# Seven state stores moved from the middle of the weight stream to behind its last load

### What is the reference?

```python
def trunk_layer(x, pos0, chunk, C0, n0, m0, buf0, ...):
    hn = rmsnorm(x, g_mix)
    proj = jnp.einsum('btd,dc->btc', hn, w_in)            # q, k, v, o, gates, u
    h_cell, C1, n1, m1 = mlstm_chunkwise(q, k, v, gates[..., :H], gates[..., H:], C0, n0, m0, chunk)
    h_m = head_rmsnorm(h_cell, g_head) * o
    u_ext = jnp.concatenate([buf0, u], axis=1)
    p = multiscale_pool(u_ext, pos0).reshape(Bx, T, N_POOL_GROUPS, POOL_GROUP_DIM)
    p = jnp.einsum('btgc,gcd->btgd', p, w_pool).reshape(Bx, T, POOL_WIDTH) * pool_scale
    mix = jnp.concatenate([h_m, p], axis=-1)
    x = x + jnp.einsum('btc,cd->btd', mix, w_out)
    h2 = rmsnorm(x, g_ffn)
    a, bu = h2 @ w_gate, h2 @ w_up                        # 1024 -> 2816
    x = x + jnp.einsum('btf,fd->btd', jax.nn.silu(a) * bu, w_down)
    return x, C1, n1, m1, u_ext[:, -POOL_BUF:]
...
y = rmsnorm(x, g_final)      # returned with the states C, n, m and the pooling rows
```

### What was edited?

The loop over the remaining 55 weight chunks, with the load of `g_tok`, now stands ahead of the seven stores and their waits.

```diff
             for j in range(J_MORE, J_POOL + NSLOT):
                 load_chunk(j)
 
+            for j in range(J_POOL + NSLOT, NCH):
+                if j == NCH - FFN_CHUNKS:
+                    sp.wait_ge(*at("h_turned"))
+                    sp.dma_start(g_tok[:], g_row_d).then_inc(g_tok_in, 16)
+                load_chunk(j)
             sp.wait_ge(*at("state_after"))
             store(C_end_d, C_st[:])
             with nc.allow_non_contiguous_dma(reason="a few words per row"):
@@ -522,11 +527,6 @@
                 store(n_s_d, s_col[:, 2, :])
             sp.wait_ge(*at("s_C"))
             store(C_s_d, C_s[:])
-            for j in range(J_POOL + NSLOT, NCH):
-                if j == NCH - FFN_CHUNKS:
-                    sp.wait_ge(*at("h_turned"))
-                    sp.dma_start(g_tok[:], g_row_d).then_inc(g_tok_in, 16)
-                load_chunk(j)
             sp.wait_ge(*at("y_second"))
             store(y_d[:, W:], y_tok[:, W:])
             sp.wait_ge(*at("y_first"))
             store(y_d[:, 0:W], y_tok[:, 0:W])
```

### Where does the old version spend its time?

The page is one execution under the profiler, slowest core; times in us unless marked ns, Lnnn a source line. Parts: engine busy times, 40 slices in busy tenths (PEclk is TensorE's granted clock), DMA queues, the critical chain, the costliest instruction groups (busy, mean ns, idle before and its releaser), DMA issues.

```text
span 273.6 us, 5463 instructions; the slowest of 8 cores (271.5 to 273.6 us)
## 1 busy us (share of the span) xinstructions
PE 264.4 (97%) x1919; PEld 246.7 (90%) x1919; DVE 144.2 (53%) x267; ACT 89.8 (33%) x175; POOL 36.3 (13%) x38
## 2 busy tenths in 40 slices
PE   7699999999999999999999998999999999999993
PEld 7699999999999879999999997999999999999982
DVE  1356517740430448151861166566676766757584
ACT  3476347030423211000323473322323333242244
POOL 2442136330000015101411100000000000000000
PEclk9799999999999999999999999999999999999998
DMA  6999667300199105999999999999999999999102
GB/s 135 282 340 315 224 186 230 87 2 0 44 288 317 43 2 137 193 332 289 335 331 325 53 63 243 343 344 336 335 330 302 315 342 327 326 346 343 43 0 80
DMA packets 19299, 60.92 MB, mean 223 GB/s; under 512 B 3524, under 2 KB 4040, under 8 KB 19272
## 3 DMA queue, kind: packets, MB, share of 16 engines
q1 hardware_dynamic: 18784, 59.51, 73.8%
q10 hardware_dynamic: 488, 1.07, 1.9%
HBM read 59.44 MB, written 1.12 MB: 221 GB/s over the span
## 4 chain that ended last, share of the span: by engine, by line
PE 89%; DVE 2%; DMA 2%; ACT 2%; issue 2%; ACTq 0%; DVEq 0%
PE ps L1288 34%; PE ps L1207 33%; PE ps L1465 10%; PE ps L1427 5%; DMA first<-w_values 2%; PE ps L1358 2%; ACT wd_hi L755 1%; ACT L758 0%; DVE gu L1148 0%; ACT xn2n L783 0%; DVE rstd L1140 0%; PE ps L1216 0%; DVE prod L1150 0%; DVE hid L1157 0%; PE ps L1377 0%
## 5 line engine op out<-in xcount | busy, mean ns | idle before, releaser
L1288 PE MATMUL ps<-kv_hi,xh_mov 128*128 128x512 f32 x336 | 63.3, 326 | 2.1 <-ACT kv_hi L622 2.1
L1288 PEld LDWEIGHTS ps<-kv_hi,xh_mov 128*128 128x128 f32 x336 | 52.8, 193 | 7.3 <-issue 2.4
L1207 PEld LDWEIGHTS ps<-xn2n,more 128*128 128x128 f32 x368 | 42.9, 191 | 2.5 <-issue 1.6
L1207 PE MATMUL ps<-xn2n,more 128*128 128x129 f32 x368 | 43.1, 274 | 1.2 <-DVE hid L1157 1.2
L1288 PE MATMUL ps<-kv_lo,xh_mov 128*128 128x512 f32 x168 | 35.0, 320 | 0.0
L1288 PEld LDWEIGHTS ps<-kv_lo,xh_mov 128*128 128x128 f32 x168 | 27.7, 190 | 2.4
L1207 PEld LDWEIGHTS ps<-xn2n,first 128*128 128x128 f32 x240 | 28.0, 191 | 0.6
L1207 PE MATMUL ps<-xn2n,first 128*128 128x129 f32 x240 | 28.1, 274 | 0.0
L776 ACT ACTIVATE hid_hi<-hid 128x128 fp32r<-128x128 f32 x22 | 6.8, 310 | 48.0 <-DVE hid L1160 46.4
L548 POOL TENSOR_TENSOR xh_mov<-xh_raw,xh_mov 128x1024 fp32r<-128x1024 f32 (+1 forms) x7 | 15.7, 2248 | 24.5 <-ACT xh_mov L629 24.5
L805 DVE SCALAR_TENSOR_TENSOR kv_lo<-first,kv_hi 128x1032 fp32r<-128x1032 f32 (+2 forms) x10 | 11.0, 1106 | 15.0 <-ACT kv_hi L622 14.8
(11 more groups left out here) (262 smaller groups left out, 367.6 us busy)
## 6 DMA issues: line engine op xcount, KB each, us to landing
more<-w_gu SPq DMA_DIRECT2D x24, 512.0 KB, 17.6
first<-w_gu SPq DMA_DIRECT2D x20, 512.0 KB, 17.9
more<-w_down SPq DMA_DIRECT2D x12, 512.0 KB, 18.3
first<-w_down SPq DMA_DIRECT2D x10, 512.0 KB, 17.7
first<-w_quo SPq DMA_DIRECT2D x8, 512.0 KB, 10.3
first<-w_kv SPq DMA_DIRECT2D x7, 516.0 KB, 12.0
more<-w_out SPq DMA_DIRECT2D x7, 512.0 KB, 9.4
xh_raw<-x_hist SPq DMA_DIRECT2D x5, 512.0 KB, 6.4
```

What stands on the lines that cost most here:

```text
L1207: ins = pe.matmul(out, w[:, i, :], mov(k), start=begin and i == 0, stop=end and i == len(ks) - 1)
L1288: ins = pe.matmul(out, tokens(j, x, k), c(w[:, k]), start=first and head, stop=last and w is kv_lo)
```

### What were the times without the change?

| | before |
|---|---|
| time, median of 3 runs | 294.23 us (291.53 to 314.98) |
| the profiled execution's own time | 275.12 us |
| its span, slowest core (all cores) | 273.6 us (271.5 to 273.6) |
| mean granted clock of TensorE, by core | 0.991 to 0.998 |
| TensorE busy | 264.4 us (97%) |
| weight loads of TensorE busy | 246.7 us (90%) |
| VectorE busy | 144.2 us (53%) |
| ScalarE busy | 89.8 us (33%) |
| read from HBM, written | 59.44 MB, 1.12 MB |

### Did it help?

The kernel needs nearly the same time, 0.42% less.

| | before | after |
|---|---|---|
| time, median of 22 runs | 277.91 us (274.12 to 314.98) | 274.14 us (273.68 to 313.73) |
| ratio of the two, 95% interval | | 0.9958 (0.9939 to 0.9977) |
| profiled execution's own time | 275.12 us | 274.75 us |
| its span, slowest core | 273.6 us (core 5) | 273.1 us (core 7) |
| TensorE busy | 264.4 us | 264.6 us |

The change makes the kernel faster by 0.4%, about 1.2 us, which is within 2% and clear of the noise. In some executions of either kernel the cores of a die show a lower granted clock and the time is 290 us or more; the ratio and the counts of core spans further on leave these out, and the ratio also those over 1.5% above the fastest of their kernel. So the three timings given before the prediction (291 to 315 us) say nothing about this change.

What follows compares the result with a forecast made beforehand. The prediction took TensorE to bound the kernel where the change acts, with the stores' delay hidden: 0 us removed, 0 us added. It forecast 273 to 275 us for the profiled execution, but 291 us for the time, between 276 and 297 us.

Steps and rivals of the forecast that it cites:

- TensorE bounds the kernel here and the weights are not late: From 150 to 165 us TensorE is busy throughout, with no wait on a load behind the stores; 20 slots hold weights ahead.
- the delay of the weight stream: From 150 to 165 us the stores cost the stream some 12 us: about 1.0 MB carried where 4.9 MB was possible.
- a single wait behind the stores: TensorE's only wait behind the stores in the middle: 1.2 us, on VectorE, none on a load.
- the sum on the path: Over the whole path the change removes 0 us and adds 0 us; the profiled execution stays at 273 to 275 us.
- the base on which the time was put: Timed runs of before, 291 to 315 us; no row shows where their extra 16 us lie.
- the end is not harmed: Behind the last load the stores end at about 255 to 260 us, 10 us before y's first store at 270.44 us.
- The feared 301 us: At the end, small packets drain more slowly and y's stores stand behind them: about 301 us; slower by over 2%, 0.08.
- The time itself, 291 us (276 to 297): Whole kernel: 291 us predicted, between 276 and 297 us, with 0.67 for a time within 2%.
- The prediction's own reading, 273 to 275 us: The profiled execution was expected to take 273 to 275 us again, with nothing removed or added on the path.
- The 12 us that were to come back: If slower transfers made weights late in timed runs, up to 12 us return, about 282 us; faster by over 2%, 0.25.

### Why was the prediction right and wrong?

**What the change gained, and why.** The kernel is 0.4% faster (ratio 0.9958, 0.9939 to 0.9977), because TensorE no longer runs out of instructions behind the stores. TensorE's instructions come in blocks of 16 KB through a DMA queue of their own (16 blocks in the span). Before the change one block of 16 KB of TensorE's instructions started at 164.3 to 168.0 us on the 8 cores, instead of 154.2 to 157.6 us after it, since the transfers were clogged by the stores' small pieces. On the two cores where it came last, TensorE stood for 1.2 and 1.5 us at 169 us, ahead of the same matmul, the one at which the next block is asked for after the change. With the stores left in the middle and only TensorE's instruction blocks moved, by 140 empty instructions, the kernel took 0.995 (0.9911 to 0.9989) of the time before: the whole gain, with no transfer changed. The times of the kernel before also spread further: of its core spans 60 of 232 were above 273 us and the longest was 278.8 us, against 1 of 152 for the changed kernel and 1 of 72 with the empty instructions. That the longest spans too are waits for this block follows from these counts alone; no trace of such an execution was taken.

**That TensorE bounds the kernel here and the weights are not late: right.** The prediction took the delay of the weight stream, some 12 us, as hidden by the 20 slots. It was: the gain does not come from the weights. (It counted a single wait behind the stores; there is a second, of 0.5 us at the last matmuls, the same in both kernels.) But the margin was thin. With `u_end` stored five times in place of once, seven of eight cores waited 4.7 to 10.8 us for the gate weights of the fifth tile, and the kernel took 1.047 of the time.

Two steps of the prediction failed: the sum on the path, and the base on which the time was put.

**"The sum on the path: 0 us removed": wrong, by 1.2 us in the profiled execution.** The prediction had seen the one wait behind the stores and took it as printed, a wait on VectorE that the change would leave alone. The profile itself spoke against that. VectorE's instruction ended at 170.25 us and TensorE began at 170.78 us; and by the code the matmul waits for the `hid` of the first tile, done at 163.8 us, not for the one named. All that it waits for by the program had been there for 4.6 us or more when TensorE stopped at 169.55 us, so the cause lay elsewhere: the table of queues shows no block of q8 from 148 to 167 us. The prediction looked at the stores' effect on the weights alone, and not at the other queues that share the DMA engines.

**That the end is not harmed: right.** The last load was foreseen at 238 us and issued at 234.2 us. The stores were to take 9 us of issue and took 15 us (235.3 to 250.6 us); they were to be over at 255 to 260 us and were at 262.0 us. The first store of `y` was issued at 269.9 us, so 8 us stayed of the 10 foreseen. The feared 301 us did not come.

**The time itself, 291 us (276 to 297): wrong, and this is the larger miss; 274.14 us was measured.** It was tied to three timings of before, 291 to 315 us, though the profiled execution had taken 275.12 us and nothing in its trace explained more. Of 22 executions of before, 17 took 274 to 280 us and five 291 us or more; after the change three of 22 did. The prediction's own reading, 273 to 275 us for the profiled execution, was the right one (274.75 us). The 12 us that were to come back if the transfers were slower in the timed runs were not there to win.

**Which stores.** With only the five small ones (62 KB) moved the kernel took 0.9954, the whole gain. With only the two large ones moved the transfers stayed slow (53 GB/s from 155 to 160 us), but the latest block started at 163.8 us instead of 168.0 us, in time, and the ratio was 0.9962 (0.9916 to 1.0008; 2 of 56 core spans above 273 us). Bytes are not the cost here: 514 KB of large stores alone left the transfers at 318 GB/s.

**What stays open.** The gain depends on the chip. Beside two sets of runs the kernel before took 275.4 and 275.7 us and lost about 0.4%; on another chip it took 273.5 us, 1 of 120 core spans was above 273 us, and the change itself was not timed there. Why a block gets through at the start of the stretch and waits in its second half was not tried. With `u_end` stored twice, on that chip, the block came no later than with one store and no time was lost, which the account above had not led one to expect. Why TensorE began only 1.7 to 5.3 us after its block had landed is open too.

### What carries over to other kernels?

Put small-piece stores where nothing else needs the queues, and count the engines' own instruction blocks among what needs them: 62 KB in pieces of 4 to 60 bytes, with 514 KB of large stores among them, held a 16 KB block of instructions back by up to 13 us, and without the large ones by up to 10 us. Where a wait names an engine that by the code was done long before, look in the table of queues for the instruction queue before believing the name, and compare the spread of the times and not only their median. And do not anchor a time on few timings that lie 6% above an execution whose trace is whole.

### What did the runs show of the hardware?

- Small pieces slow everything in the queues: with 1,300 packets under 512 bytes from 148 to 167 us a core moved 107 GB/s, with 200 of them 335 GB/s. In the records the first large store's packets of 2 KB took 0.09 us each (median), and those of the second, behind the small ones, 0.9 to 1.5 us each from 152 to 156 us (means of the 8 cores). The Trainium skill, page "DMA: Bandwidth & Descriptors", section "Specifications", puts the least size for full rate at 512 bytes; the traces agree, in that the 2 KB pieces alone left 318 GB/s.
- TensorE's instructions come in blocks of 16 KB every 10 to 17 us here (core 5 after the change, 130 to 186 us), and 140 empty instructions move the moment of a block by about 7 us (155 to 148 us). A block that ended by 167.9 us was in time for a use at about 169 us; one that ended at 168.5 us was not, and TensorE began 1.7 to 1.8 us after the end of such a block. With `u_end` stored five times it began 4.8 to 5.3 us after.
